# An MLP of two layers on one core: from one fused loop with block products in the second matmul to two phases through memory with block products in both

## The chip, the core and the metric

One NeuronCore of a Trainium2 chip runs the whole kernel. The metric is device time in microseconds (us): the median of several executions of one program. Engines are called by their names in the profile: PE is TensorE (PEld its weight loads), DVE is VectorE, ACT is ScalarE, POOL is GpSimd, SP is SyncE, which here only issues DMAs. SBUF is the on-chip memory of 128 partitions, PSUM holds what matmuls accumulate (8 banks of 512 floats a partition).

## The reference, cut to what matters

Two layers. In each, a token mixer (not touched by the change) adds to x, and then an MLP does:

```python
S, D_MODEL, D_FF, DEPTH = 1024, 1024, 4096, 2
h2 = _rmsnorm(x, norm2_g[l])
x = x + jnp.square(jax.nn.relu(h2 @ w_ff1[l])) @ w_ff2[l]
```

The first matmul multiplies 1024 tokens x 1024 by W1 (1024 x 4096), the second 1024 x 4096 by W2 (4096 x 1024).

## The kernel before

**Precision.** Each factor of a large matmul is split into a high part, a copy rounded to fp32r, and a low part, the rest. `hi*hi + hi*lo + lo*hi` replaces one fp32 product, so each tile of 128 x 128 weights by 512 columns takes three matmuls. High parts are made on ACT (casts), low parts on DVE or POOL (subtracts).

**Block products.** A product of 2x2 blocks is done with seven block products in place of eight. Its price is sums of input blocks (DVE subtracts and adds) and a fixed order in which products are added up.

**Stages of a layer.** Norm and input projection, convolution and attention, recurrence and output projection, and then the MLP. Each begins and ends with a barrier of all engines. The MLP stage first norms and transposes x into `hTh` and `hTl` (`norm_f` on DVE, `norm_hi` on ACT, `norm_t` on PE).

**The fused loop.** The MLP goes over 16 steps p of 256 hidden channels, each with two halves b of 512 tokens. For each (p, b), PE multiplies W1 for step p+1 the plain way (`hidden_part`, L1212: 48 matmuls of 512 columns) in between the seven products of W2 for step p (`product`, L1229: 42 matmuls). So 90 matmuls make a half. ACT applies relu and square (`hidden`, L707, L709), casts W1 (L691), W2 (L700) and u (L722, L723). DVE makes the input sums of u (L1603 to L1609) and of W2 (L1624 to L1630), u's low parts (L1614, L1617), and adds every finished product from PSUM into the resident result xs (`add`, L1592: 128x1024, seven for each half). POOL makes the low parts of W1 (L908) and W2 (L912). SP loads W1 and W2 (L414, L418). Nothing but weights moves during the loop. Step 0 of the first matmul runs ahead, in quarters of 256 columns between the transposes of the norm; PE then waits for the first u.

**What sets the order.** All orders are written by hand. An engine works its instructions off in order, and a wait holds back all that is queued behind it:

```python
def product(p, b, r):
    if r == 0:
        pe.wait_ge(u_lo, l * (2 * HALVES) + (p * 4 + (2 * b + 3)))
    if b == 0:
        pe.wait_ge(m2_lo, l * (7 * CH) + (p * 7 + (r + 1)))
    if r in (1, 3, 4, 5, 6):
        pe.wait_ge(f_acc, base + {1: 1, 3: 3, 4: 4, 5: 5, 6: 7}[r])
```

Of the kernel before, what the change touches and what calls it, by code (L numbers as in the profile page):

```python
# [37 lines left out]
def trunk_kernel(nc, x, wtoken, wstream, rows, norm_g, cols, rope, consts, selector, out):  # L38
    LN_KAPPA = math.log(4.0 * math.sqrt(P))
    es = ExitStack()  # L40
    with es:
# [6 lines left out]
        class Region:  # L48
# [24 lines left out]
        hTh = wide("hTh", [P, KT, S], F32R)  # L73
        hTl = wide("hTl", [P, KT, S], F32R)
# [100 lines left out]
        mf = Region(qk_r.at)  # L175
        raw1 = [mf(f"rawf{a}", [P, D], F32) for a in range(2)]
        raw2 = mf("raw2", [P, 2, D], F32)
        tS = mf("tS", [P, 3, 512], F32)
        w1h = mf("w1h", [P, 2, D], F32R)
        w1l = mf("w1l", [P, 2, D], F32R)  # L180
        uq = [mf(f"uq{b}", [P, 2, 512], F32) for b in range(2)]
        uS = mf("uS", [P, 3, 256], F32)
        w2h = mf("w2h", [P, 7, 512], F32R)
        w2l = mf("w2l", [P, 7, 512], F32R)
        uh0 = mf("uh0", [P, 7, 256], F32R)
        ul0 = mf("ul0", [P, 7, 256], F32R)
# [13 lines left out]
        aD = nc.dram_tensor("aD", [NT, P, 512], F32, kind="Internal").ap()  # L200
        x_t = x.rearrange("o (t p) d -> (o t) p d", p=P)
# [18 lines left out]
        a_gN, a_abs, a_exp, a_ln, a_logf = [sem(f"a_{n}") for n in ("gN", "abs", "exp", "ln", "logf")]  # L220
# [9 lines left out]
        b_sq, b_ss, b_ms, b_rs, b_rc, b_rsn, b_add, b_rq = [sem(f"b_{n}") for n in ("sq", "ss", "ms", "rs", "rc", "rsn", "add", "rq")]  # L230
# [3 lines left out]
        b_qkt, b_qS, b_k, b_kp, b_sc, b_mx, b_nm, b_sk = [sem(f"b_{n}") for n in ("qkt", "qS", "k", "kp", "sc", "mx", "nm", "sk")]  # L234
# [16 lines left out]
        c_num, c_kv, c_up, c_dn, c_dm, c_dx, c_rr, c_r2, c_vv, c_sq, c_v2, c_rs, c_f, c_hn = [  # L251
            sem(f"c_{n}") for n in ("num", "kv", "up", "dn", "dm", "dx", "rr", "r2", "vv", "sq", "v2", "rs", "f", "hn")]
# [3 lines left out]
        f_u, f_rel, f_sq, f_y, f_acc = [sem(f"f_{n}") for n in ("u", "rel", "sq", "y", "acc")]  # L256
        u_sum, u_hi, u_lo = [sem(f"u_{n}") for n in ("sum", "hi", "lo")]
        m1_raw = [sem(f"m1_raw{a}") for a in range(2)]
        m1_hi, m1_lo = sem("m1_hi"), sem("m1_lo")
        m2_raw, m2_sum, m2_hi, m2_lo = [sem(f"m2_{n}") for n in ("raw", "sum", "hi", "lo")]  # L260

        U_AT = (2, 0, 4, 5, 6, 1, 3)
        W_AT = ((1, 0), (0, 0), 0, 1, (1, 512), (0, 512), 2)
        BANK = (2, 0, 4, 0, 4, 0, 0)
        TILE2 = ((0, 0), (0, 0), (2, 512), (0, 512), (0, 512), (2, 512), (2, 0))
# [19 lines left out]
        def _(sp):  # L287
# [14 lines left out]
            with sp.Fori(0, DEPTH) as l:  # L302
# [21 lines left out]
                sp.wait_ge(s_spill, (l + 1) * (16 * NT))  # L324
# [48 lines left out]
                def load_c(j, p, first):  # L373
# [18 lines left out]
                    sp.dma_start(xt[p][:], out_t[i]).then_inc(c_xt[p], 16)  # L392

# [19 lines left out]
                def load_w1(p, a):  # L413
                    sp.dma_start(raw1[a][:], wstream[l, p * 4 + (UB + UC + a)]).then_inc(m1_raw[a], 16)  # L414

                def load_w2(p):
                    for a in range(2):
                        sp.dma_start(raw2[:, a, :], wstream[l, p * 4 + (UB + UC + 2 + a)]).then_inc(m2_raw, 16)  # L418
                load_w1(0, 0); load_w1(0, 1); load_w2(0)
                barrier(sp, p_sp, (p_pe, p_act, p_dve, p_pool), l * PHASES + 3)  # L420

                for a in range(2):
                    sp.wait_ge(m1_lo, l * HALVES + (a + 1))
                    load_w1(1, a)
# [12 lines left out]
                for b in range(2):
                    sp.wait_ge(f_acc, l * (7 * HALVES) + (7 * (HALVES - 1 + b) + 1))
                    for t in range(4):
                        sp.dma_start(out_t[b * 4 + t], xs[:, b * 4 + t, :]).then_inc(s_spill, 16)  # L440
                barrier(sp, p_sp, (p_pe, p_act, p_dve, p_pool), l * PHASES + 4)
            sp.wait_ge(s_spill, (DEPTH + 1) * (16 * NT))


        def w2_from(r):
            if isinstance(W_AT[r], int):
                return tS[:, W_AT[r], :]
            a, c = W_AT[r]
            return raw2[:, a, c:c + 512]
# [12 lines left out]
        def _(act):  # L462
# [29 lines left out]
            with act.Fori(0, DEPTH) as l:  # L492
# [234 lines left out]
                for t in range(NT):  # L727
# [3 lines left out]
                    if t == 4:  # L731
                        hidden_first(0, 0)
# [990 lines left out]
```

## Time and profile before

| | |
|---|---|
| median of 3 runs | 2406.27 us (2405.28 to 2407.17) |
| the profiled execution | 2407.71 us, its span 2405.9 us |
| PE busy | 2279.0 us, 95% of the span |
| DVE busy | 1536.9 us, 64% |
| POOL busy | 827.4 us, 34% |
| ACT busy | 801.7 us, 33% |
| HBM read, written | 138.57 MB, 31.54 MB |

The span runs from the first to the last instruction of one execution. A busy share is an average over all stages. Matmuls are pipelined: the start of one follows the start of the last by less than the duration shown, so PE's pace is read from the distance of starts or from a whole group of matmuls, not from the mean duration.

### The profile page before, as it was taken

Reading aid. Unit: us, or ns where it says so; the run is one execution under the profiler, and the core shown is the slowest. Engines: PE = TensorE matmul, PEld = TensorE weight load, DVE = VectorE, ACT = ScalarE, POOL = GpSimd, SP = SyncE. Lnnn points to the kernel's source line nnn. Section 1 sums busy time; section 2 is a strip of 40 time slices with the busy share of each in tenths; the row PEclk is TensorE's granted clock in tenths of the full one; section 3 lists DMA queues with packets and bytes.
Section 4 is the critical chain, followed back from the end, with each engine's and each line's share of the span. In section 5 each row is a group of like instructions: output and inputs, shape, how many; then the busy total and the mean of one; then the engine's idle time right before and its main releaser. Section 6 shows DMA issues by size and latency. Waiting matters only on the chain.

```text
span 2405.9 us, 36025 instructions
## 1 busy us (share of the span) xinstructions
PE 2279.0 (95%) x12356; PEld 1923.3 (80%) x12356; DVE 1536.9 (64%) x1838; ACT 801.7 (33%) x1436; POOL 827.4 (34%) x641
## 2 busy tenths in 40 slices
PE   6999979988999999999879999799799999999997
PEld 6988868877888888888679888688778888888886
DVE  4048753356777778777740487533567777777876
ACT  4133332233333333333241334322333333333331
POOL 4235421233242424334142453221333424242431
PEclk9999989989999999999989999899899999999999
DMA  6222332202011121211142222322011211112111
GB/s 252 94 70 72 104 110 66 96 18 70 35 52 52 35 70 35 70 35 52 45 150 84 66 86 90 109 66 96 26 63 35 70 35 54 51 35 70 35 52 70
DMA packets 83368, 166.87 MB, mean 69 GB/s; under 512 B 18008, under 2 KB 45272, under 8 KB 83168
## 3 DMA queue, kind: packets, MB, share of 16 engines
q1 hardware_dynamic: 68064, 142.79, 18.0%
q10 hardware_dynamic: 15232, 23.16, 2.7%
q8 instruction: 40, 0.66, 0.1%
q14 instruction: 32, 0.26, 0.0%
HBM read 138.57 MB, written 31.54 MB: 71 GB/s over the span
## 4 chain that ended last, share of the span: by engine, by line
PE 84%; DVE 6%; issue 6%; ACT 2%; POOL 1%; ACTq 1%; DVEq 0%; SPq 0%; POOLq 0%
PE ps L958 29%; PE ps L1229 24%; PE ps L1212 23%; DVE xs L1592 2%; DVE ul L1617 2%; PE ps L1054 1%; PE ps L1130 1%; PE ps L1124 1%; PE ps L1153 1%; PE ps L949 1%; PE ps L1154 1%; DVE y L1278 1%; PE ps L1082 1%; PE ps L1069 1%; PE ps L1126 1%
## 5 line engine op out<-in xcount | busy, mean ns | idle before, releaser
L1592 DVE TENSOR_TENSOR xs<-ps,xs 128x1024 f32<-128x1024 f32 x448 | 546.9, 1221 | 310.1 <-PE ps L1229 307.5
L1229 PE MATMUL ps<-w2h,uh 128*128 128x512 f32 x896 | 356.0, 397 | 35.2 <-DVE xs L1592 19.4
L1212 PE MATMUL ps<-hTh,w1h 128*128 128x512 f32 x960 | 374.2, 390 | 0.0
L1212 PE MATMUL ps<-hTl,w1h 128*128 128x512 f32 x960 | 374.1, 390 | 0.0
L1212 PE MATMUL ps<-hTh,w1l 128*128 128x512 f32 x960 | 374.1, 390 | 0.0
L912 POOL TENSOR_TENSOR w2l<-raw,w2h 128x512 fp32r<-128x512 f32 x128 | 169.1, 1332 | 586.8 <-ACT w2h L700 586.8
L1229 PE MATMUL ps<-w2l,uh 128*128 128x512 f32 x896 | 351.2, 392 | 0.0
L1229 PE MATMUL ps<-w2h,ul 128*128 128x512 f32 x896 | 350.8, 392 | 0.0
L1229 PEld LDWEIGHTS ps<-w2h,uh 128*128 128x128 f32 x896 | 169.3, 189 | 86.6 <-DVE xs L1592 36.3
L912 POOL TENSOR_TENSOR w2l<-tS,w2h 128x512 fp32r<-128x512 f32 x96 | 172.8, 1802 | 183.3 <-ACT w2h L700 183.3
L1212 PEld LDWEIGHTS ps<-hTl,w1h 128*128 128x128 f32 x960 | 180.7, 188 | 38.0
L1212 PEld LDWEIGHTS ps<-hTh,w1h 128*128 128x128 f32 x960 | 180.8, 188 | 37.7
L1212 PEld LDWEIGHTS ps<-hTh,w1l 128*128 128x128 f32 x960 | 180.5, 188 | 37.8
L1229 PEld LDWEIGHTS ps<-w2h,ul 128*128 128x128 f32 x896 | 169.5, 189 | 36.1
L1229 PEld LDWEIGHTS ps<-w2l,uh 128*128 128x128 f32 x896 | 169.7, 189 | 33.8
L908 POOL TENSOR_TENSOR w1l<-rawf,w1h 128x1024 fp32r<-128x1024 f32 x64 | 155.8, 2437 | 99.4 <-ACT w1h L691 95.9
L958 PE MATMUL ps<-whi,hTh 128*128 128x258 f32 x640 | 184.3, 288 | 1.9 <-POOL wlo L834 0.9
L707 ACT ACTIVATE uq<-ps 128x512 f32<-128x512 f32 x120 | 71.8, 599 | 338.4 <-PE ps L1212 335.0
L958 PE MATMUL ps<-wlo,hTh 128*128 128x258 f32 x640 | 181.9, 284 | 0.0
L958 PE MATMUL ps<-whi,hTl 128*128 128x258 f32 x640 | 181.5, 284 | 0.0
L722 ACT CAST uh<-uq 128x1024 fp32r<-128x1024 f32 x64 | 67.3, 1052 | 291.1 <-DVE uS L1609 291.1
L958 PE MATMUL ps<-hTh,whi 128*128 128x512 f32 x384 | 156.0, 406 | 0.0
(198 smaller groups left out, 4295.9 us busy)
## 6 DMA issues: line engine op xcount, KB each, us to landing
raw<-in_wstream SPq DMA_DIRECT2D x104, 512.0 KB, 4.5
rawf<-in_wstream SPq DMA_DIRECT2D x64, 512.0 KB, 4.6
raw<-in_wtoken SPq DMA_DIRECT2D x20, 516.0 KB, 6.1
zD<-zst ACTq DMA_DIRECT2D x80, 129.0 KB, 1.8
xt<-out_y SPq DMA_DIRECT2D x16, 512.0 KB, 3.4
out_y<-xs SPq DMA_DIRECT2D x16, 512.0 KB, 4.0
zq<-zD SPq DMA_DIRECT2D x16, 320.0 KB, 2.7
xs<-in_x ACTq DMA_DIRECT2D x8, 512.0 KB, 11.1
```

Of the source, the lines that this page charges most:

```text
L707: nc.scalar.activation(uq[b][:, a, :], ps[:, bank, :], ACT.Relu).then_inc(f_rel, 1)
L722: nc.scalar.copy(uh[b][:, 0:4, :], uq[b][:].rearrange("p a (h c) -> p (a h) c", c=256)).then_inc(u_hi, 1)
L908: nc.gpsimd.tensor_tensor(w1l[:, a, :], raw1[a][:], w1h[:, a, :].bitcast(F32), ALU.subtract).then_inc(m1_lo, 1)
L912: nc.gpsimd.tensor_tensor(w2l[:, r, :], w2_from(r), w2h[:, r, :].bitcast(F32), ALU.subtract).then_inc(m2_lo, 1)
L949: mm = pe.transpose(ps[:, bank + k // 4, (k % 4) * P:(k % 4) * P + P], ybuf[t % 2][:, k * P:(k + 1) * P], ident[:])
L958: mm = pe.matmul(out_ap, a, b, start=(c == 0), stop=(c == n - 1))
L1054: pe.matmul(ps[0:64, SB + h // 4, m * P:(m + 1) * P], qS[b0:b0 + DH, m * P:m * P + 64], kw0[b0:b0 + DH, :], start=True, stop=True)
L1069: mm = pe.transpose(ps[:, TB + h // 4, (h % 4) * P:(h % 4) * P + P], pr[:, h, :], ident[:])
L1212: mm = pe.matmul(ps[:, 6 + a, :], w, x, start=(c % 24 == 0), stop=(c % 24 == 23))
L1229: mm = pe.matmul(ps[:, BANK[r] + tp, :], u, w[:, r, :], start=(r < 3 and j == 0), stop=(j == 2), skip_group_check=True)
L1592: V.tensor_tensor(y, ps[:, BANK[r]:BANK[r] + 2, :], y, ALU.add).then_inc(f_acc, 1)
L1617: V.tensor_tensor(ul[b][:, 4:7, :], uS[:], uh[b][:, 4:7, :].bitcast(F32), ALU.subtract).then_inc(u_lo, 1)
```

## The change

The MLP becomes two phases. In the **first**, u for all 4096 channels is made and stored to memory; in the **second**, it is loaded again and multiplied by W2. A chunk is 256 hidden channels by all 1024 tokens; there are 16 (j = 0 to 7, c = 0, 1).

First phase. Chunks 0 and 1 are multiplied the plain way (192 matmuls of 256 columns as before, then 96 of 512). The 14 others take seven products of 12 matmuls each, 84 where there were 96. The blocks of hT are summed once (`t_step`: ten DVE operations of 128x2048), and cast and subtracted (`sum_hi` on ACT, `sum_lo` on POOL). W1's blocks are summed for each chunk (`w1_sums`) and their low parts are subtracted on DVE (`w1_lo`); POOL has nothing in this part. Products are added into u by DVE (five adds of 128x512 a chunk), u's sums and splits are made, and SP stores u's high and low parts (`store_u`: 8 DMAs a chunk, 3.67 MB in runs of 1 KB). W1 has one buffer, `raw1`, for the products.

Second phase. Eight groups g of 512 channels: each of the seven products sums two chunks in PSUM before it is added to xs, 168 matmuls a group over two token halves. That makes 14 adds of 128x1024 a group, where the fused loop has 28 for the same channels. SP loads W2 (2.1 MB) and u (7.3 MB) for each group. Xs is stored before the MLP and loaded again, since its space is used. W2's low parts stay on POOL, in pieces of 1024 columns.

Outside the MLP, some semaphores are merged and hT's layout changes, with the same operations. The diff, cut to its core:

```diff
+                sp.wait_ge(m1_lo, l * FM + 8)
+                alone(sp)
+                load_w1(1, 0, raw1)
+                store_u(0, 0)
+                def stream_1(j, c):
+
+                    sp.wait_ge(m1_lo, l * FM + (j * 14 + (7 * (c - STD) + 4 * STD + 7)))
+                    alone(sp)
+                    if c == 0:
+                        load_w1(j, 1, raw1)
+                        store_u(j - 1, 1)
...
+                def phase_1(j, c):
...
+                        hidden(jp, cp, 3, A12, None, f_w, added(l, jp, cp, 5))
+                    w1_hi(j, c, 6)
+                    first_copy(j, c, made(l, j, c, 1))
+                    u_his(jp, cp)
+                    w1_hi(jn, cn, 0); w1_hi(jn, cn, 1); w1_hi(jn, cn, 2)
+                    hidden(j, c, 0, A11, ps[:, 4 * s, :], f_m, made(l, j, c, 2))
+                    w1_hi(jn, cn, 3)
+                    hidden(j, c, 1, A22, None, f_w, added(l, j, c, 3))
+                    w1_hi(jn, cn, 4)
+                    hidden(j, c, 2, A21, None, f_w, added(l, j, c, 4))
+                    w1_hi(jn, cn, 5)
...
+                    for pos, (r, bank, first) in enumerate(((1, 0, True), (6, 1, True), (5, 2, True), (2, 0, False), (7, 3, True), (3, 2, False), (4, 3, False))):
+                        pe.wait_ge(m1_lo, made(l, j, c, r))
+                        if r in (2, 3, 4):
+                            pe.wait_ge(f_w, added(l, j, c, {2: 1, 3: 2, 4: 3}[r]))
...
+                def product_2(g, b, r, first):
...
+                    if r in (6, 7, 3, 4):
+                        pe.wait_ge(y_acc, n + POS2[{6: 1, 7: 6, 3: 5, 4: 7}[r]] + 1)
...
+                t_step(0, raw_of(1), H[12], H[11], SUB)
+                t_step(1, tf[1][:, 0], L[12], L[11], SUB)
+                t_step(2, raw_of(1), raw_of(1), tf[1][:, 0], ALU.add)
+                t_step(3, raw_of(2), H[22], raw_of(1), SUB)
+                t_step(4, raw_of(2), raw_of(2), L[22], ALU.add)
+                u_sums(0, 0)
+                u_los(0, 0, 0)
+                t_step(5, raw_of(4), H[21], raw_of(2), SUB)
+                t_step(6, raw_of(4), raw_of(4), L[21], ALU.add)
+                u_los(0, 0, 1)
+                w1_sums(1, 0)
+                dve.wait_ge(f_m, l * FM + 6)
+                t_step(7, Z[0], H[22], H[12], SUB)
+                t_step(8, Z[1], L[22], L[12], SUB)
+                t_step(9, Z[1], Z[1], Z[0], ALU.add)
+                for pos in range(5):
+                    w1_lo(1, 0, pos)
+                def phase_1(j, c):
...
+                        dve.wait_ge(f_m, made(l, jp, cp, 4))
+                        up = uf[1 - c % 2][:, A12, :]
+                        V.tensor_tensor(up, ps[:, (4 - o) + 3, :], up, ALU.add).then_inc(f_w, 1)
+                    u_sums(jp, cp)
...
+                    w1_lo(j, c, 6)
+                    dve.wait_ge(f_m, made(l, j, c, 6))
+                    dve.wait_ge(f_m1, l * (CH - STD) + (j * 2 + (c - 1)))
+                    V.tensor_tensor(u[:, A12, :], ps[:, o + 1, :], u[:, A12, :], ALU.add).then_inc(f_w, 1)
+                    u_los(jp, cp, 0)
...
+                    V.tensor_tensor(u[:, A22, :], ps[:, o + 2, :], u[:, A12, :], ALU.add).then_inc(f_w, 1)
+                    w1_sums(jn, cn)
+                    w1_lo(jn, cn, 0); w1_lo(jn, cn, 1)
+                    u_los(jp, cp, 1)
+                    w1_lo(jn, cn, 2)
...
+                    V.tensor_tensor(u[:, A22, :], ps[:, o + 3, :], u[:, A22, :], ALU.add).then_inc(f_w, 1)
+                    w1_lo(jn, cn, 3); w1_lo(jn, cn, 4)
+                    dve.wait_ge(f_m, made(l, j, c, 3))
+                    V.tensor_tensor(u[:, A21, :], ps[:, o + 2, :], u[:, A12, :], ALU.add).then_inc(f_w, 1)
+                    w1_lo(jn, cn, 5)
...
+                w2_sums(0, 1)
+                u_sums(LAST, 1)
+                add(0, 0, 1, True)
+                u_los(LAST, 1, 0)
+                add(0, 0, 5, True)
...
+                def half_1(g, first, more):
+                    add(g, 1, 1, first)
                     if more:
...
+                        w2_sums(g + 1, 0)
+                    add(g, 1, 5, first)
                     if more:
...
+                        w2_sums(g + 1, 1)
+                    for r in (6, 3, 7, 2, 4):
+                        add(g, 1, r, first)
```

`made` and `added` are the counts by which a product of a chunk is finished, and an add is done. Products run in the order 1, 6, 5, 2, 7, 3, 4 in the first phase (`pos` 0 to 6 of `w1_hi` and `w1_lo` follow it) and 1, 5, 6, 3, 7, 2, 4 in the second.

## Rows read from the trace of the kernel before

**Rows 1.** The page: busy us, share of the span, instructions of two engines.

```profile
PE 2279.0 (95%) x12356; PEld 1923.3 (80%) x12356; DVE 1536.9 (64%) x1838; ACT 801.7 (33%) x1436; POOL 827.4 (34%) x641
```

**Rows 2.** Busy time by stretch: PE, PEld, DVE, ACT, POOL, then clock, DMA share, GB/s.

```profile
540.90:548.70 7.80, 0.00 (x0) 0.00 (x0) 4.86 (x4) 4.90 (x8) 3.54 (x3) 0.63 0.37 134
548.70:1184.50 635.80, 627.42 (x2736) 513.68 (x2736) 487.27 (x462) 218.46 (x317) 228.92 (x135) 1.00 0.14 46
```

**Rows 3.** The chain of waits in order of time: start us, us, what.

```profile
548.71 2.92 PE ps L1229 x6
551.63 2.14 PE ps L1212 x6
553.77 1.36 PE ps L1229 x6
...
1184.52 11.95 PE ps L1229 x42
```

**Rows 4.** Groups by line and shape: busy us, mean ns, idle before.

```profile
L1592 DVE TENSOR_TENSOR xs<-ps,xs 128x1024 f32<-128x1024 f32 x448 | 546.9, 1221 | 310.1 <-PE ps L1229 307.5
L1624 DVE TENSOR_TENSOR tS<-raw 128x512 f32<-128x512 f32 x32 | 21.8, 682 | 0.0
L1614 DVE TENSOR_TENSOR ul<-uq,uh 128x1024 fp32r<-128x1024 f32 x64 | 77.8, 1216 | 2.2 <-ACT uh L722 2.2
L700 ACT CAST w2h<-raw 128x512 fp32r<-128x512 f32 x128 | 79.3, 623 | 92.7 <-PE ps L1229 89.7
L722 ACT CAST uh<-uq 128x1024 fp32r<-128x1024 f32 x64 | 67.3, 1052 | 291.1 <-DVE uS L1609 291.1
L709 ACT ACTIVATE uq<-uq 128x512 f32<-128x512 f32 x120 | 75.9, 632 | 3.8
L912 POOL TENSOR_TENSOR w2l<-raw,w2h 128x512 fp32r<-128x512 f32 x128 | 169.1, 1332 | 586.8 <-ACT w2h L700 586.8
L908 POOL TENSOR_TENSOR w1l<-rawf,w1h 128x1024 fp32r<-128x1024 f32 x64 | 155.8, 2437 | 99.4 <-ACT w1h L691 95.9
```

**Rows 5.** DVE in order of time, 533 to 542 us.

```profile
533.29 1.23 DVE L1284 TENSOR_TENSOR hTl<-ps,hTh 128x1024 fp32r<-128x1024 f32 x1 [2.24 <-ACT hTh L483]
534.43 0.68 DVE L1624 TENSOR_TENSOR tS<-raw 128x512 f32<-128x512 f32 x1
535.03 0.69 DVE L1625 TENSOR_TENSOR raw<-raw 128x512 f32<-128x512 f32 x1
...
537.95 1.51 DVE L1603 TENSOR_TENSOR uS<-uq 128x256 f32<-128x256 f32 x1
539.38 1.51 DVE L1604 TENSOR_TENSOR uq<-uq 128x256 f32<-128x256 f32 x1
540.82 1.48 DVE L1607 TENSOR_TENSOR uS<-uS,uq 128x256 f32<-128x256 f32 x1
```

**Rows 6.** POOL in order of time, the same stretch.

```profile
535.85 3.33 POOL L912 TENSOR_TENSOR w2l<-tS,w2h 128x512 fp32r<-128x512 f32 x2 [19.02 <-ACT w2h L700]
539.14 2.88 POOL L912 TENSOR_TENSOR w2l<-raw,w2h 128x512 fp32r<-128x512 f32 x2
```

**Rows 7.** DMA issues, whole run: count, KB each, median us to landing.

```profile
rawf<-in_wstream SPq DMA_DIRECT2D x64, 512.0 KB, 4.6
```

**Rows 8.** One line's instructions, L414: durations of an issue, min/median/max ns.

```profile
L414 SPq DMA_DIRECT2D rawf<-in_wstream x64: 332/333/333, 468.5 to 2293.8; - x64
DMA to landing us min/median/max: 3.1/4.6/6.9
```

**Rows 9.** DMA queues, 60 to 150 us: packets, MB, share of 16 engines.

```profile
q10 hardware_dynamic: 4319, 3.96, 12.9%
```

**Rows 10.** DMA queues, 600 to 700 us.

```profile
q1 hardware_dynamic: 1255, 4.55, 13.2%
```

More of the change, by code:

```diff
@@ L392, in load_c @@
                     sp.dma_start(xt[p][:], out_t[i]).then_inc(c_xt[p], 16)
+                    if not (first or (isinstance(j, int) and i < 2)):
+                        sp.dma_start(out_t[i - 2], xs[:, i - 2, :]).then_inc(s_spill, 16)
                 def unit_c(k):
@@ new lines, in first_copy, with u_his @@
+                def first_copy(j, c, count):
+                    act.wait_ge(f_m, count)
+                    act.wait_ge(u_lst, l * (64 * CH) + (j * 128 + 64 * (c - 1)))
+                    nc.scalar.copy(uf[c % 2][:, A12, :], ps[:, 4 * (c % 2), :]).then_inc(f_m1, 1)
+                def u_his(j, c):
+                    for part in range(2):
+                        act.wait_ge(u_sum, l * (4 * CH) + (j * 8 + (4 * c + (3, 4)[part])))
+                        if part == 0 and not (isinstance(j, int) and j == 0 and c == 0):
+                            act.wait_ge(u_hst, l * (64 * CH) + (j * 128 + 64 * c))
+                        if part == 0:
+                            act.wait_ge(f_sq, l * (4 * CH) + (j * 8 + (4 * c + 4)))
+                        i0, i1 = PARTS[part]
+                        nc.scalar.copy(uh[:, i0:i1, :], uf[c % 2][:, i0:i1, :]).then_inc(u_hi, 1)
@@ L931, in _ @@
+                with pool.Fori(0, GR) as g:
+                    for r in ORD2:
+                        w2_lo(g, r)
                 barrier(pool, p_pool, (p_pe, p_sp, p_dve, p_act), l * PHASES + 4)
@@ new lines, in product_1 @@
+                def product_1(r, bank, first, last):
+                    xh, xl = right(r)
+                    s = SLOT[r]
+                    for k in range(4):
+                        h_, l_ = w1s[:, s, 0, k * P:k * P + P], w1s[:, s, 1, k * P:k * P + P]
+                        for i, (w, x) in enumerate(((h_, xh), (h_, xl), (l_, xh))):
+                            mm = pe.matmul(ps[:, bank, :], w, x[:, k, :], start=(first and k == 0 and i == 0), stop=(k == 3 and i == 2),
+                                           skip_group_check=True)
+                    mm.then_inc(f_m, 1)
@@ L1248, in _ @@
+                for b in range(2):
+                    for r in ORD2:
+                        product_2(0, b, r, True)
+                alone(pe)
+                with pe.Fori(1, GR) as g:
+                    for b in range(2):
+                        for r in ORD2:
+                            product_2(g, b, r, False)
                 barrier(pe, p_pe, (p_act, p_sp, p_dve, p_pool), l * PHASES + 4)
@@ new lines, in _, with w2_sums @@
+                phase_1(1, 0); phase_1(1, 1)
+                with dve.Fori(2, LAST) as j:
+                    phase_1(j, 0); phase_1(j, 1)
+                phase_1(LAST, 0)
+                def w2_sums(g, part):
+                    n = l * (4 * GR) + g * 4
+                    b11, b12, b21, b22 = [raw2[:, :, a, c:c + 512] for a in range(2) for c in (0, 512)]
+                    if part == 0:
+                        dve.wait_ge(m2_raw, l * (64 * GR) + (g * 64 + 64))
+                        V.tensor_tensor(tS[0][:], b12, b11, ALU.subtract).then_inc(m2_sum, 1)
@@ L1634, in _ @@
[L1634 to L1645 removed]
+                        V.tensor_tensor(tS[2][:], b21, tS[1][:], ALU.subtract).then_inc(m2_sum, 1)
```

778 lines of the change are left out of this document (475 added, 303 removed).

## The prediction

> **What bounds the kernel now.** The page comes first: PE is busy 95% of the span, DVE 64% [rows 1], so the first question is how much PE time the change saves, and the second who then falls behind. Next the busy time by stretch: in the fused loop PE shows 627.4 of 635.8 us at full clock, DMA 0.14 [rows 2]. The true pace stands in the chain of waits: six matmuls of 512 columns take 1.36 us, so one takes 0.2267 us [rows 3]. The loop and its last 42 matmuls are 2784 matmuls, 631.1 us; they take 635.8 + 11.95 = 647.8 us [rows 2, 3]. So PE loses only 16.6 us a layer there, and 8 us ahead of it, when it waits for the first u [rows 2]. The DVE adds behind the products take 1.221 us each and wait on PE, not the reverse [rows 4]. PE bounds the MLP; DVE is near behind.
>
> **Two habits of DVE and POOL** decide the rest. From DVE's and POOL's rows of 534 to 542 us: while POOL rests, DVE's 128x512 operations on SBUF start 0.60 us apart (0.68 long). Once POOL has work queued, every DVE operation on SBUF, even of 256 columns, takes 1.5 us, because the two take turns, one whole instruction each [rows 5, 6]. Adds that read PSUM are not held: 448 of them average 1.221 us [rows 4]. So in the first phase, where POOL rests, DVE runs clean; at the start of the MLP and in the second phase it does not.
>
> **The change, part by part** (per layer; both layers are alike).
>
> *Matmuls.* 14 chunks take 84 in place of 96: 168 fewer, 168 x 0.2267 = 38.1 us less. W2's count stays (8 x 168 = 1344). The 16.6 us that the loop loses now goes too: -54.7 us together. What follows is paid against it.
>
> *Start of the products.* PE has 96 plain matmuls (21.8 us) after the quarters, until 540.7 + 21.7 = 562.4 us on the clock of before. The first product needs `w1_lo(1, 0, 0)`, which stands on DVE behind nine more things. DVE is free at 534.5 [rows 5]. A column costs 1.05 ns (0.68 us at 512, 1.22 at 1024 [rows 4]), so 2048 columns take 2.28 us. Ten `t_step`s 22.8; u_sums 2.7; two u_los 1.75 + 2.28; w1_sums 2.7; the low part 0.7: 32.9 us. POOL's pieces of 2048 columns are 4.7 us (1.33 at 512, 2.44 at 1024 [rows 4]); three of the four stand in DVE's way, each with a turn: 14.1. Waits for ACT's cast of u and the rest of POOL's last plain piece add 2. That makes 583.6, a gap of 21 us in place of 8: +13.3 us. Without the turns it would be 7 us, -1. After the 8 us gap PE's first twelve matmuls took 2.92 + 2.14 us, not 2.72 [rows 3]: a restart costs 2.3 us; it was inside the 16.6, so it is added again: +2.3.
>
> *First phase, the middle.* PE needs 84 x 0.2267 = 19.0 us a chunk. DVE's own work is 20 operations of 512 columns (5 adds, 4 u_sums, 4 w1_sums, 7 w1_lo) at 0.60 to 0.65, and u_los of 1536 and 2048 columns, 3.9 us: 17 us. ACT has 13. All fit, but they form a ring, since there is one `raw1`: the load of chunk n+1 may start only when `w1_lo` of chunk n is through. Round the ring, from a load's issue to the next: two issues at 0.33 [rows 8] and 4.6 to landing [rows 7], 5.0; w1_sums 2.5; two w1_lo 1.2; u_los of 2048 2.2; w1_lo 0.6; add (the one that product 4 waits for) 0.65; ACT relu, square, cast 0.63 + 0.63 + 0.62 and handing over, 1.95 [rows 4]; w1_lo 0.7; add 0.6; ACT the same 1.95; w1_lo 0.7; add 0.6; u_sums 2.5; w1_lo 0.6. Sum 21.7 us. So PE stops before product 4 of each chunk for 2.7 us; 12 chunks: +32.4. The cover, if the ring were open, would be DVE's own 17 us: 0. If a load takes the longest seen, 6.9 us [rows 8], it is 12 x 5.0 = +60. I take the ring with the median, as the load runs with no other ahead of it: the stores of the chunk before come behind it in the queue.
> The Trainium skill (DMA: Bandwidth & Descriptors, Bandwidth) gives 6.15 us for 1 MB, on another issuing engine. By it each ring would be 1.15 us longer, the kernel 28 us slower than forecast. The rows here have 3.1 to 6.9 with median 4.6 for half a MB, two in flight [rows 8].
>
> *SP and DMA.* SP gets 8 more issues a chunk, 2.7 us of 21.7; nothing urgent is queued behind them. Packets of about 1 KB take 0.129 x 16 x 90 / 4319 = 43 ns [rows 9]; 3584 a chunk over 16 engines, 9.6 us. W1's 256 packets at 0.132 x 16 x 100 / 1255 = 168 ns [rows 10] are 2.7 us. 12.3 of 19.0 us: hidden. Second phase: 9.4 MB a group at 4.55 MB / 13.2 us = 345 GB/s [rows 10], 27.3 of 38.1 us: hidden, with loads issued 27 us ahead. The xs round trip sits beside the recurrence and the last chunk: 0.
>
> *Turn from first to second phase.* DVE's row ahead of the first add into xs is w2_sums, u_sums of the last chunk, and then between adds u_los; POOL makes seven low parts in the same time, in turns. Product 4 of the last chunk waits about 3 us (DVE stands behind W2's first load), product 6 of group 0 waits for the add of product 1: 3 us with no turns, 12 with one at each DVE operation. Nearest row: the same mix at 535 to 542 us, with turns at each [rows 5, 6]. I take 10, bounds 0 and 20.
>
> *Second phase.* Adds halve, so in the first half of tokens PE runs clean. In the second half, DVE has add(1), two w2_sums of 1024, add(5), two w2_sums, add(6). POOL starts on W2's low parts just then (a part's space is free when its product is done). Product 3 may start 5.3 us after product 1 ends and needs add(5): 1.2 + 1.2 + one POOL turn 2.4 + 1.2 + 1.2 = 7.2 us: 1.9 late. Product 7 needs add(6), behind the other two sums and another POOL turn: 2.2 more. 7 groups x 4.1 = +28.7; with POOL always yielding 0.
>
> *Sum:* -54.7 + 13.3 + 2.3 + 32.4 + 10 + 28.7 = +32.0 us a layer, +64 in all. Against the profiled execution, 2407.7 us, that is 2472; the median lies 1.4 lower: 2470.
>
> **Rivals.**
> *The rings are open* (faster). If ACT and DVE hand over sooner or the load lands in under 2.3 us of its 5.0, the first phase loses nothing, and if POOL does not take its turn between two DVE sums, the second neither. Against it: turns in rows 5 and 6; for it: only 2.7 of 21.7 us must go. Both gone: 2470 - 65 - 57 = 2348; one of the two gone: near 2410. The sign turns where start, ring, turn and second phase together cost 54.7 us a layer; I have them at 86.7.
> *DMA becomes the bound* (slower still). Per group 9.4 MB in 42.2 us need 223 GB/s. Should the u loads and stores run at 200 GB/s, a group would take 47 us: +5 x 8 x 2 = 80, and 2550. Against it: 345 GB/s, and 0.14 share now.
> *The ring is worse*: loads compete with u's stores and take 6.9 us: 2470 + 55 = 2525. The slow part is the same, only its size differs.
> *The change does not do what it says* (matmul counts unchanged): not open, the counts follow from the code.
>
> **Numbers.** Forecast (a loss in start, ring and second phase of the sizes above, 2440 to 2500): 0.45. Worse ring 0.10, DMA bound 0.04: slower. Rings partly open: 0.16, 2380 to 2430, of which 0.05 is within 0.2% (4.8 us, about what a measurement can tell), 0.03 slower and 0.08 faster. Rings open, 2330 to 2380: 0.25. So faster 0.33, same 0.05, slower 0.62. The forecast's own range is 2440 to 2500; the range of 8 in 10 reaches down to 2350 and up to 2520, leaving out some 0.1 on each side.
>
> **What would show it.** A product of the first phase (its line after the change) in steps of 2.72 us, and a chunk every 21.7 us with PE idle ahead of product 4, released by a DVE add; first-phase DVE operations at 0.68 us with POOL idle. A gap of 21 us after the plain matmuls, released by DVE. In the second phase PE waits of about 2 us, twice a group, released by the xs add, and w2_sums averaging well over 1.22 us. DMA share near 0.6 in both. The prediction is wrong if chunks come every 19 us, or if groups take 38; it is wrong in mechanism if PE waits for DMA.

## The result, and the profile after

The changed kernel takes 2528.71 us (median of 4 runs, 2526.84 to 2532.16); the kernel before, on the same chip, 2405.99. The ratio is 1.0511, with a 95% interval of 1.0493 to 1.0529: slower by 5.1%, 122.7 us. The forecast was 2470, the range 2350 to 2520. The measured time lies 9 us above the range. The sign was right, and the loss was twice what was forecast.

The page after (answers to [rows 1]; busy us, share of the span, instructions):

```profile
PE 2254.0 (89%) x12020; PEld 1892.9 (75%) x12020; DVE 1493.8 (59%) x1828; ACT 856.4 (34%) x1444; POOL 714.9 (28%) x489
```

PE has 336 matmuls fewer, as the change says, and its busy share fell from 95% to 89%. No engine took its place: DVE is at 59%. So the time went into waits, and into stretches at a lower clock behind them. The stretches of layer 0 (columns as in [rows 2]): the start, 13 chunks of the first phase by products, the last chunk, group 0 of the second phase, and six groups behind it.

```profile
560.11:578.83 18.72, 0.01 (x1) 0.00 (x1) 18.65 (x10) 3.28 (x6) 8.85 (x2) 0.60 0.19 63
578.80:876.80 298.00, 265.92 (x1088) 213.96 (x1089) 219.23 (x289) 162.45 (x235) 4.57 (x1) 0.94 0.61 206
876.80:902.20 25.40, 20.87 (x84) 16.80 (x83) 16.41 (x17) 11.74 (x15) 7.81 (x2) 0.90 0.69 264
902.20:969.90 67.70, 47.72 (x176) 37.79 (x175) 40.29 (x27) 16.82 (x18) 29.74 (x11) 0.83 0.87 328
969.90:1220.00 250.10, 231.87 (x1009) 188.15 (x1008) 149.01 (x108) 43.62 (x42) 112.12 (x43) 1.00 0.62 227
```

A chunk takes 298.0 / 13 = 22.9 us (PE needs 19.0); from the second on it is 22.5 to 22.6. Groups behind the first take 41.7 us (PE needs 38.1), but group 0 takes 67.7.

**The start.** PE in order of time: the plain matmuls end at 560.1, and the first product waits 18.7 us for a low part that DVE makes.

```profile
554.74 5.38 PE L1168 MATMUL ps<-hT,w1s 128*128 128x512 f32 x23
578.83 5.49 PE L1430 MATMUL ps<-hT,w1s 128*128 128x512 f32 x12 [18.71 <-DVE w1s L1868]
```

DVE in the same stretch (first three rows) and POOL (the fourth): a DVE operation of 2048 columns that takes 2.29 us takes 6.66 beside POOL's pieces, and a sum of 512 columns takes 4.98.

```profile
555.75 2.29 DVE L1876 TENSOR_TENSOR tf<-tf,hT 128x2048 f32<-128x2048 f32 x1
557.96 6.66 DVE L1849 TENSOR_TENSOR uf<-uf,uh 128x2048 fp32r<-128x2048 f32 x1
564.54 4.98 DVE L1855 TENSOR_TENSOR sS<-rawf 128x512 f32<-128x512 f32 x1
```
```profile
555.79 13.17 POOL L1125 TENSOR_TENSOR tT<-tf,tT 128x2048 fp32r<-128x2048 f32 x2 [7.34 <-DVE tf L1876]
```

**The first phase.** The chain of waits around the ring, from one load's issue (793.07) to another's (815.58), both of `rawf`, W1's single buffer:

```profile
793.07 0.14 SPq L460
...
793.93 4.78 DMA rawf<-in_wstream
798.73 0.14 DVE sS L1855
...
805.36 0.61 DVE uf L1929
806.02 8.49 PE ps L1430 x36
...
814.81 0.70 DVE w1s L1868
815.58 0.13 SPq L460
```

Load, sums, low parts, an add, and the low part that lets the next load go: 22.5 us. This turn of the ring passes over 36 matmuls; in the turns between (the one at 771 us is such) the chain goes over DVE's adds and ACT's relu, square and cast instead, and takes as long. Before product 4 PE stands still for 0.45 to 4.1 us a chunk, some 3.3 and 1.7 by turns, 2.4 on the mean. Behind a gap of 3 us PE runs at half clock for a moment (clock is the third number from the end; 0.50 is 1.2 of 2.4 GHz):

```profile
783.50:786.50 3.00, 2.98 (x7) 2.40 (x8) 1.73 (x3) 1.76 (x3) 0.00 (x0) 0.50 1.02 338
...
790.00:795.00 5.00, 5.00 (x24) 4.10 (x23) 3.06 (x6) 4.51 (x6) 0.00 (x0) 1.00 0.12 25
```

**The turn.** PE in order of time, from the last chunk into the second phase: four waits, 24.5 us.

```profile
899.52 5.49 PE L1430 MATMUL ps<-tT,w1s 128*128 128x512 f32 x12 [4.53 <-DVE uf L1985]
...
920.51 24.54 PE L1478 MATMUL ps<-w2s,uk 128*128 128x512 f32 x96 [9.82 <-DVE xs L1963]
953.15 4.57 PE L1478 MATMUL ps<-w2s,uk 128*128 128x512 f32 x12 [8.10 <-DVE xs L1963]
959.78 5.52 PE L1478 MATMUL ps<-w2s,uk 128*128 128x512 f32 x16 [2.06 <-DVE xs L1963]
```

All are put down to DVE. DVE's own rows tell two stories. The 9.8 us is an add queued behind the last chunk's sums of u, which take 2.8 us each in turns with POOL. The 8.1 us is an add queued behind a sum that waits 8.7 us for a DMA, W2's second load:

```profile
910.98 2.84 DVE L1836 TENSOR_TENSOR uf<-uf 128x512 f32<-128x512 f32 x1
...
916.67 2.65 DVE L1841 TENSOR_TENSOR uf<-uf 128x512 f32<-128x512 f32 x1
919.25 1.21 DVE L1963 TENSOR_TENSOR xs<-ps,xs 128x1024 f32<-128x1024 f32 x1
...
949.60 1.23 DVE L1945 TENSOR_TENSOR tS<-raw 128x1024 f32<-128x1024 f32 x1 [8.73 <-DMA raw<-in_wstream]
```

And the chain of waits tells why that load is late. It is issued from 937.2 on, behind the eight stores of the last chunk (L476, L482), whose issues took SP 0.39 to 3.36 us each; an issue took 0.33 in [rows 8]. SP was late before them, too: it had waited until 916.5 us, by an explicit wait in the code ahead of u's load, for stores of the chunk before to land (the first row). No run takes that wait away.

```profile
909.14 7.39 DMA uD<-uf
...
920.91 0.39 SPq L476
...
921.34 2.53 SPq L476
...
935.31 1.52 SPq L482
...
937.17 0.98 SPq L508
...
940.78 8.80 DMA raw<-in_wstream
949.60 0.06 DVE tS L1945
```

**The second phase** loses 3.6 us a group (41.7 less 38.1), 3.0 of it in two waits; forecast 4.1. A sum of 1024 columns beside POOL takes 3.42 us, not 1.22, and the add behind it is late:

```profile
993.91 3.42 DVE L1946 TENSOR_TENSOR raw<-raw 128x1024 f32<-128x1024 f32 x1
997.26 1.21 DVE L1963 TENSOR_TENSOR xs<-ps,xs 128x1024 f32<-128x1024 f32 x1
```
```profile
998.52 3.01 PE L1478 MATMUL ps<-w2s,uk 128*128 128x512 f32 x12 [1.49 <-DVE xs L1963]
1003.10 1.19 PE L1478 MATMUL ps<-w2s,uk 128*128 128x512 f32 x4 [1.56 <-DVE xs L1963]
```

### The profile page after: what moved, and what is told of

Its sections match the earlier page's. It is cut to its first block, busy times and chain, and to the rows that moved or that the text cites. A ratio compares the mean times of both kernels' runs of the same rounds, so it can differ in the third digit from the quotient of the medians.

```text
span 2526.9 us, 36612 instructions
## 1 busy us (share of the span) xinstructions
PE 2254.0 (89%) x12020; PEld 1892.9 (75%) x12020; DVE 1493.8 (59%) x1828; ACT 856.4 (34%) x1444; POOL 714.9 (28%) x489
## 4 chain that ended last, share of the span: by engine, by line
PE 58%; DVE 15%; issue 12%; DMA 6%; SPq 4%; ACT 3%; DVEq 1%; ACTq 1%; POOL 1%; POOLq 0%
PE ps L1168 27%; PE ps L1478 18%; DMA rawf<-in_wstream 5%; PE ps L1430 4%; DVE w1s L1868 2%; SPq L476 2%; DVE uf L1849 2%; DVE xs L1963 2%; DVE tS L1949 1%; ACT w1s L849 1%; PE ps L1263 1%; DVE uf L1835 1%; ACT uf L863 1%; SPq L482 1%; PE ps L1159 1%
## 5 line engine op out<-in xcount | busy, mean ns | idle before, releaser
L1478 PE MATMUL ps<-w2s,uk 128*128 128x512 f32 x2688 | 629.3, 395 | 75.2 <-DVE xs L1963 75.2
L1478 PEld LDWEIGHTS ps<-w2s,uk 128*128 128x128 f32 x2688 | 510.5, 191 | 194.3 <-DVE xs L1963 87.9
L1963 DVE TENSOR_TENSOR xs<-ps,xs 128x1024 f32<-128x1024 f32 x224 | 273.9, 1223 | 269.6 <-PE ps L1478 268.1
L1430 PE MATMUL ps<-hT,w1s 128*128 128x512 f32 x1344 | 321.3, 395 | 38.3 <-DVE w1s L1868 37.4
L1430 PE MATMUL ps<-tT,w1s 128*128 128x512 f32 x1008 | 273.3, 430 | 73.5 <-DVE uf L1929 64.4
L1430 PEld LDWEIGHTS ps<-hT,w1s 128*128 128x128 f32 x1344 | 257.8, 192 | 95.1 <-DVE w1s L1868 38.3
L1430 PEld LDWEIGHTS ps<-tT,w1s 128*128 128x128 f32 x1008 | 208.6, 209 | 131.0 <-DVE uf L1929 75.4
L1168 PE MATMUL ps<-hT,whi 128*128 128x512 f32 x768 | 245.7, 401 | 0.0
L1168 PE MATMUL ps<-whi,hT 128*128 128x258 f32 x1280 | 239.8, 287 | 2.2 <-DVE hT L1524 1.4
L1168 PEld LDWEIGHTS ps<-whi,hT 128*128 128x128 f32 x1280 | 202.0, 191 | 4.3 <-issue 3.5
L944 ACT CAST w2s<-raw 128x1024 fp32r<-128x1024 f32 x64 | 67.2, 1050 | 389.2 <-PE ps L1478 324.4
L1168 PEld LDWEIGHTS ps<-hT,whi 128*128 128x128 f32 x768 | 140.6, 188 | 32.4 <-issue 1.4
L881 ACT CAST uh<-uf 128x1536 fp32r<-128x1536 f32 x64 | 105.4, 1695 | 21.7 <-DVE uf L1838 19.4
```

The source lines that it names most:

```text
L881: nc.scalar.copy(uh[:, i0:i1, :], uf[c % 2][:, i0:i1, :]).then_inc(u_hi, 1)
L944: nc.scalar.copy(w2s[r][:, 0], w2_from(r)).then_inc(m2_hi, 1)
L1168: mm = pe.matmul(out_ap, a, b, start=(c == 0), stop=(c == n - 1))
L1430: mm = pe.matmul(ps[:, bank, :], w, x[:, k, :], start=(first and k == 0 and i == 0), stop=(k == 3 and i == 2), skip_group_check=True)
L1478: mm = pe.matmul(ps[:, bank + tp, :], u, w2s[r][:, w, k, :], start=(r in (1, 2, 5) and k == 0 and i == 0), stop=(k == 1 and i == 2), skip_ ...
L1963: V.tensor_tensor(y, ps[:, bank:bank + 2, :], y, ALU.add).then_inc(y_acc, 1)
```

## The experiments

Each is the changed kernel (2528.7 us) with one edit. The kernel before took 2405.3 to 2407.3 us beside them.

**1. The ring opened: a second slot for product 4's weights.** The last low part of a chunk then doesn't wait until product 4 of the chunk before has left the slot.

```diff
+        def slot_of(r, c):
+            return 6 + c % 2 if r == 4 else SLOT[r]
-                        act.wait_ge(f_m, made(l, j, c - 1, r))
+                        act.wait_ge(f_m, made(l, j, c - (2 if r == 4 else 1), r))
```

(The cast and the low part of the seventh product move to the end of the list made ahead.)

> The changed kernel with product 4's W1 block in two slots by turns (slot 7 is empty after the plain chunks), so that its cast and its low part come at the end of the phase before, not behind the next one's sums; the load of the next W1 then starts about 4 us earlier, while adds and sums run. Ring theory (the chunk is as long as the chain load, sums, lows, adds, casts: 22.6 us): the load and 3.7 us of VectorE work leave the chain, VectorE's own 17 us and its hand-overs with ScalarE remain, so a chunk takes 19.8 us, 2.8 us less for 13 chunks and 2 layers: 2528.7 - 73 = 2456. Rival, memory traffic (chunks are long because 3.7 MB of stores and the load share the DMA engines): the load starts earlier but lands as late as now, a chunk stays over 22 us, 2520 to 2530. Second rival, clock (the half-rate stretches after each 3 us gap are a cost of their own): with the gaps under 1 us the clock in the first phase rises from 0.94 to 1.00 in either case where the gaps go; the chunk cannot then get shorter than the 19.8 above.

Measured: 2458.88 us, ratio 1.0226 (1.0209 to 1.0243); 69.8 us less. The loads of W1, SP in order of time (start us, us):

```profile
710.39 0.99 SPq L464 DMA_DIRECT2D rawf<-in_wstream  x2
730.38 0.98 SPq L464 DMA_DIRECT2D rawf<-in_wstream  x2
750.14 0.99 SPq L464 DMA_DIRECT2D rawf<-in_wstream  x2
```

19.9 us apart, where they were 22.6. PE's gaps are 0.45 and 0.63 us. The traffic is the same, so it was not memory that held the chunks at 22.6: the ring was.

**2. W1's low parts on GpSimd** (all but the first product chunk's): the part of the change that lets GpSimd rest in the first phase, undone.

```diff
+                w1_lo(1, 1)
+                with pool.Fori(2, LAST + 1) as j:
+                    w1_lo(j, 0); w1_lo(j, 1)
                 with pool.Fori(0, GR) as g:
```

> The changed kernel with the low parts of W1 in the first phase on GpSimd (all but those of the first product chunk); this undoes the part of the change that lets GpSimd rest. VectorE loses 7 operations of 0.60 us a chunk, GpSimd gets 7 of 1.33 us. Ring theory with turns: the ring gets rid of 3.8 us of lows on VectorE, and gets GpSimd's low parts at 1.33 and turns of 1.3 us with w1_sums, u_sums and u_los in their place, at least five: a chunk of 23 to 25 us, 2540 to 2590. Rival, VectorE's load is what counts: a chunk of 20 us, 2460.

Measured: 2461.54 us, ratio 1.0241 (1.0224 to 1.0258); 67.2 us less, and loads 19.5 us apart. A miss: I expected 2540 to 2590, since the turns would cost more than they give; the time is that of the rival, 2460. The turns are there; DVE in order of time:

```profile
729.38 1.78 DVE L1849 TENSOR_TENSOR uf<-uf 128x512 f32<-128x512 f32 x1
731.09 1.77 DVE L1851 TENSOR_TENSOR uf<-uf 128x512 f32<-128x512 f32 x1
```

A sum takes 1.77 us in place of 0.69. But the seven low parts no longer stand in DVE's row between the adds, and DVE adds from PSUM while POOL makes one (0.68 us at 723.91, not held). The ring now runs over POOL. It waits for the first cast of the new W1, makes the seven low parts, and the next load goes (SP's row); DVE enters only by its sums and its turns:

```profile
718.82 1.69 POOL L1147 TENSOR_TENSOR w1s<-rawf,w1s 128x512 fp32r<-128x512 f32 x1 [5.94 <-ACT w1s L849]
...
730.58 1.73 POOL L1147 TENSOR_TENSOR w1s<-rawf,w1s 128x512 fp32r<-128x512 f32 x1
732.64 0.98 SPq L460 DMA_DIRECT2D rawf<-in_wstream  x2
```

With one slot and a closed ring, the place in DVE's queue was worth more than its speed. So some 67 us hang on where the low parts of W1 are made, as long as the ring is closed. They are not a second loss beside the 70 us of run 1: both runs bring the loads from 22.6 us to below 20, and run 11 has the two together.

**3. SP's order at the turn**: the stores of the last chunk behind the loads of group 1.

```diff
-                store_u(LAST, 1)
                 def stream_2(g, first):
                     load_w2(g + 1)
...
+                    if first:
+                        store_u(LAST, 1)
```

> The changed kernel with the stores of the last chunk's u (3.7 MB) issued behind the loads of group 1, not ahead of them; nothing reads them before group 7. Theory: VectorE's add of product 5 in group 0 stands behind W2's sums, which wait for W2's second load, which is queued on SyncE's queue behind those stores (issued from 920.9 to 936.8 us). With the stores moved the gaps of 8.1 and 2.1 us at 945 and 958 us shrink to the 3 us that every group has: 7 us a layer, 2515. Rival, the waits come from VectorE and GpSimd taking turns there: the gaps stay, 2529.

Measured: 2519.62 us, ratio 1.0482 (1.0465 to 1.0500); 9.1 us less. In group 0 the waits of 8.1 and 2.1 us became 1.49 and 1.56, like those of every other group. That shows SP's order as their cause. But part came back one group later (the two last rows), since W2's third load now stands behind the stores:

```profile
945.90 3.01 PE L1480 MATMUL ps<-w2s,uk 128*128 128x512 f32 x12 [1.49 <-DVE xs L1965]
...
989.31 4.61 PE L1480 MATMUL ps<-w2s,uk 128*128 128x512 f32 x12 [3.19 <-DVE xs L1965]
995.95 14.37 PE L1480 MATMUL ps<-w2s,uk 128*128 128x512 f32 x55 [2.02 <-DVE xs L1965]
```

**4. W2's sums earlier**: the sums for group g+1 in the first half of group g, where POOL is quiet.

```diff
                 with dve.Fori(1, GR - 1) as g:
                     for r in ORD2:
                         add(g, 0, r, False)
+                        if r == 7:
+                            w2_sums(g + 1, 0)
+                        if r == 2:
+                            w2_sums(g + 1, 1)
```

> The changed kernel with W2's sums for the next group made in the first token half, for groups 1 to 6, not between the first two adds of the second half. Theory of the second phase: PE's two waits of 1.5 us and the slow matmuls around them in each group come from the adds of products 5 and 6 standing behind two sums each and a GpSimd turn. Moved, a group takes 38.1 us in place of 41.7 for six groups: 3.6 x 6 x 2 = 43 us less, 2486. Rival, loads of u (9.4 MB a group) or W2's low parts on GpSimd hold the pace: a group stays near 41.7, 2525 to 2530.

Measured: 2486.84 us, ratio 1.0341 (1.0324 to 1.0359); 41.9 us less. Behind group 0 PE doesn't wait any more:

```profile
961.80:1240.00 278.20, 275.06 (x1212) 227.47 (x1212) 151.60 (x126) 47.50 (x45) 111.41 (x47) 1.00 0.62 225
```

**5. The clock alone**: twelve matmuls whose result nobody reads fill PE's hole before product 4, in the third to the thirteenth of the 14 chunks that are done by products.

```diff
+                        if r == 4 and not (isinstance(j, int) and j == 1):
+                            for _ in range(12):
+                                pe.matmul(ps[:, (4 - o) + 1, :], w1s[:, 7, 0, 0:P], b_at_h[22][:, 0, :], start=True, stop=True)
```

> PE gets twelve matmuls of 512 columns of work whose result nobody reads, ahead of its wait for the add that product 4 needs, in chunks 2 to 14 of each layer; everything else is as after the change. Ring theory: PE stands still 2.5 us a chunk on the mean there (3.3 and 1.7 in turns) for an add that DVE makes, and the ring (load, sums, low parts, adds, ACT) does not pass through PE's pace. Twelve matmuls of 512 columns are 2.7 us at full clock, so they fill the hole: loads stay 22.6 us apart, the time stays at 2529 within 15 us (in the chunks with the small hole PE may come up to 1 us late), and the granted clock, 0.50 to 0.61 behind each hole now, stands at 1.00 through the phase. Rival (the clock is a cost of its own, since PE at half clock after each hole is what delays the next product): with the holes filled the clock stays up and the chunk gets shorter, by up to 1.5 us a chunk, 40 us in all: 2490.

Measured: 2526.98 us, ratio 1.0498 (1.0482 to 1.0515). The clock of the phase went from 0.94 to 0.98, the time by 2 to 3 us (against the kernel before, the ratio fell by 0.0013, which is within the intervals):

```profile
578.80:876.80 298.00, 284.09 (x1212) 230.23 (x1212) 218.25 (x289) 161.21 (x232) 4.58 (x1) 0.98 0.60 203
```

The half clock behind each gap is a mark of the waits, and costs nothing that the runs can tell in the first phase as long as the ring is closed: PE has 12 matmuls a chunk to give away there.

**6. Adds of group 0 among the sums of u**, with SP's order of run 3.

```diff
                 w2_sums(0, 1)
-                u_sums(LAST, 1)
                 add(0, 0, 1, True)
-                u_los(LAST, 1, 0)
                 add(0, 0, 5, True)
+                u_sums(LAST, 1, (0, 1))
+                add(0, 0, 6, True)
+                u_sums(LAST, 1, (2,))
```

> The order of SP at the turn as in the run with the stores behind the loads (2519.6), and on DVE the first five adds into xs of group 0 stand between the last chunk's four sums of u instead of behind them. Theory: the wait of 9.8 us in group 0 is an add queued behind four sums that take 2.8 us each in turns with GpSimd; it shrinks to under 3 us, and since what is put off is needed only by the last chunk's stores, 7 us a layer are won over that run: 2505. Rival (the low parts on GpSimd or the product itself end last there, so the wait only moves to the next product, or to the last chunk's u in group 7): 2515 to 2525.

Measured: 2524.19 us, ratio 1.0489 (1.0473 to 1.0505): a miss of the 2505 expected, and inside the rival's 2515 to 2525. The 9.8 us wait shrank to 1.04, but in the second half of group 0 a wait of 8.35 us stands:

```profile
919.22 14.06 PE L1480 MATMUL ps<-w2s,uk 128*128 128x512 f32 x60 [1.04 <-DVE xs L1968]
...
944.97 5.49 PE L1480 MATMUL ps<-w2s,uk 128*128 128x512 f32 x12 [8.35 <-DVE xs L1968]
```

Behind the 9.8 us wait stood another: PE, now sooner, meets the sum that waits for W2's second load. DVE's row: `tS<-raw` at 941.42, 7.88 us idle for the DMA.

**7. The start: hT's low parts on DVE**, so that POOL is quiet.

```diff
-                sum_lo(0, 1); sum_lo(1, 2)
-                sum_lo(2, 4)
-                sum_lo(3, 3)
...
+                sum_lo(0, 1)
                 u_sums(0, 0)
...
+                w1_lo(1, 0, 0); w1_lo(1, 0, 1); w1_lo(1, 0, 2)
+                sum_lo(2, 4)
+                sum_lo(3, 3)
```

(The first group of lines is POOL's, the others DVE's.)

> The four low parts of hT's summed blocks (128x2048 each) are subtracted on DVE instead of GpSimd, which is then quiet once its part of the plain chunks is done. Turns theory: at the start of the products DVE loses 14 us to GpSimd's four long pieces, and the same four cost it 4 x 2.3 = 9.1 us when it makes them itself, of which the last two (4.6 us) stand behind the low parts that the first product waits for; the gap of 18.7 us shrinks by 14.1 - 4.6 = 9.5 at most, and some of it goes into the wait for the first products that need those blocks: 5 to 9 us a layer, 2511 to 2519. Rival (what GpSimd does beside DVE is nearly free, as the run with W1's low parts on GpSimd said): the gap grows by the 4.6 us or more: 2535 to 2545.

Measured: 2513.75 us, ratio 1.0444 (1.0428 to 1.0460); 15.0 us less. The gap went from 18.7 to 10.0 us with more work on DVE:

```profile
570.47 4.88 PE L1427 MATMUL ps<-hT,w1s 128*128 128x512 f32 x12 [10.02 <-DVE w1s L1865]
```

**8. All parts together** (the edits of runs 1, 4, 6 and 7).

> All together: two slots for product 4's weights, so that the last low part of a chunk doesn't wait for the product before; stores of the last chunk behind the loads of the second phase's group 1; adds among the last sums; W2's block sums of the next group made during the first half of a group; the start's low parts on DVE. If the gains add up: 2529 - 70 (spare slot) - 26 (turn: 9 for the order of loads, 15 for the adds) - 42 (second phase) - 14 (start) = 2377, faster than the kernel before (2406) by 1.2%. If they overlap (a wait taken away shows another that ends just behind it), 2390 to 2420.

Measured: 2399.49 us (8 runs), ratio 0.9972 (0.9962 to 0.9983): just faster than the kernel before, by 7 us, and 22 us behind the sum of the parts. PE's waits at the turn remained and grew: 8.3 us in group 0, 11.9 in group 1, both for an add behind a sum that waits for W2's load.

**9. The turn once more**, against the changed kernel: run 6, with the stores one group later still, and in group 0 the sums for group 1 behind later adds.

```diff
+                    if first:
+                        for r in ORD2:
+                            add(g, 1, r, first)
+                            if r == 6:
+                                w2_sums(g + 1, 0)
+                            if r == 3:
+                                w2_sums(g + 1, 1)
+                        return
```

> The turn from first to second phase alone, once more: the first adds of group 0 between the last chunk's sums of u (as in the run with turn adds, 2524), the last chunk's stores on SP only behind W2's load for group 2, and in group 0 the block sums of W2 for group 1 behind the third and fourth add of the second half instead of behind the first and second. Theory: in that run the wait only moved to an add that stood on DVE behind a sum waiting for W2's second load (8.35 us, with 1.1 behind it, and 2.3 more in group 1, where W2's third load stood behind the stores). The load lands some 18 us after its issue, as it stands behind 4 MB of xs and u. With the sums put behind adds whose products are done sooner, PE waits under 2 us there: 9 to 11 us a layer are won, 2504 (2500 to 2508). Rival (the low parts on GpSimd for group 1 then come too late, and PE waits for them at the start of group 1): no gain, 2520 to 2530.

Measured: 2499.73 us, ratio 1.0387 (1.0370 to 1.0405); 29.0 us less than the changed kernel. What is left there beyond the usual two waits is one of 5.5 us, for an add behind two sums in turns with POOL. These sums are late themselves: shortly before them DVE had stood still for 2.87 us until a piece of xs had landed and for 2.65 us until W2's second load had:

```profile
955.20 5.09 PE L1482 MATMUL ps<-w2s,uk 128*128 128x512 f32 x15 [5.46 <-DVE xs L1970]
```

**10. All parts with this turn** (the edits of runs 1, 4, 7 and 9; in group 1 the sums for group 2 also stand in the second half).

> The run with all parts (2399.5) with the same mending of the turn, and W2's sums made in the first half of a group from group 2 on only. There PE stood still for 8.3 + 1.2 us in group 0 and 11.9 us in group 1 of each layer, all for an add queued behind a sum that waits for a load of W2. If those go but for 2 us: 2399.5 - 2 x 19.4 = 2361, faster than the kernel before by 1.9%. Rival (the low parts for groups 1 and 2 end last then): 2375 to 2395.

Measured: 2374.96 us (2371.92 to 2377.22), ratio 0.9864 (0.9848 to 0.9881): faster than the kernel before by 1.4%, though 14 us short of what I expected, and at the near end of the rival's 2375 to 2395. The 11.9 us wait in group 1 is gone (1.45 and 1.29 are left), but of the one in group 0 there remain 5.4 us, as in run 9. Its page, and the stretches of layer 0 (the first phase, and what lies behind group 0's waits; the stretch between has the clock 0.96 and a DMA share of 0.97):

```profile
PE 2217.7 (93%) x12020; PEld 1872.6 (79%) x12020; DVE 1432.4 (60%) x1836; ACT 859.3 (36%) x1444; POOL 639.6 (27%) x481
```
```profile
570.79:856.82 286.03, 271.73 (x1165) 219.88 (x1165) 234.10 (x307) 173.46 (x249) 6.29 (x2) 0.99 0.69 235
...
906.63:1180.87 274.24, 271.50 (x1188) 223.78 (x1188) 149.04 (x123) 45.14 (x43) 111.07 (x47) 0.99 0.64 236
```

The parts add up: 69.8 + 41.9 + 29.0 + 15.0 = 155.7 us less than the changed kernel, and together they gave 2528.7 - 2375.0 = 153.7. That it fits so closely is in part luck, since run 10 leaves run 4's edit out in group 1, and its turn still waits for data.

**11. The same with W1's low parts on GpSimd** (edit of run 2).

> The same with W1's low parts of chunks 3 to 15 on GpSimd instead of DVE. With the second slot a chunk takes about 20.1 us in place of PE's 19.0; with these low parts on GpSimd and one slot it took 19.5. If DVE's queue is what is left of the ring: 19.2 us a chunk, 0.9 x 13 x 2 = 23 us less than the run before in this list, 2338. Rival (turns: DVE's SBUF sums and GpSimd's low parts alternate, and with the ring open DVE's own sum of a chunk, 13 us and 9 turns, ends last): no gain or up to 20 us slower, 2361 to 2381.

Measured: 2374.62 us (2370.13 to 2383.14), ratio 0.9861 (0.9845 to 0.9877): the same time, where I expected 2338, and inside the rival's 2361 to 2381. Where the ring is open, the move that gave 67 us gives nothing; PE's gaps before product 4, behind the first chunk, are 0.7 to 1.7 us in its first phase, in place of 0.4 to 0.6. That fits the rival's turns.

## Why the prediction was right, and where it was wrong

**Right in mechanism, three times of four.** All that PE saves is paid back in waits for DVE, at the four places that were named, and every wait that the profile shows there is released as the prediction said: by `w1_lo` at the start, by an add before product 4, by adds into xs in the second phase. Runs 1, 4, 7 and 9 took them away or shortened them one by one. At the turn, though, a good part of the loss has causes that the prediction did not have. The rival that DMA bounds the second phase fell: 0.62 of the DMA engines' time in groups 1 to 6, and 41.7 us a group, not 47. The open rings, to which 0.25 went, didn't come by themselves.

Step by step, per layer, measured less forecast:

| step | forecast | measured | difference |
|---|---|---|---|
| start: the first product | at 583.7 us | at 578.8 us, behind a gap of 18.7 (forecast 21.3) that begins 2.3 us sooner | -4.9 |
| first phase, 13 chunks | 247.5 + 32.4: PE's 19.04 each, and 2.7 in twelve (a restart apart) | 298.0, 18.1 more, of which the restart's 2.3 was in the forecast | +15.8 |
| turn: last chunk and group 0, above PE's 19.0 + 38.1 and group 0's usual 4.1 | 10 | 93.1 - 57.1 - 4.1 = 31.9 | +21.9 |
| groups behind group 0 | 42.2 each, six groups | 41.7 each | -3.1 |

Together +29.7 us, in two layers 59.4; 2528.7 - 2470 = 58.7. The cut between first phase and turn at 876.8 us lies inside the thirteenth chunk's last product, which ends at 878.6; by that end, 1.9 us more belong to the first phase (+17.7) and less to the turn (+20.0).

The rival of a worse ring named 2525, close to the 2528.7 measured. That is chance: its load of 6.9 us was 4.78 for the data, and more than half of what the forecast lacked lies outside the ring.

**The step that failed most is the turn:** "I take 10, bounds 0 and 20". It held only the turns between DVE and POOL, and of these the middle value; the 9.8 us wait is of that kind, and "12 with one at each DVE operation" was the one to take (3 + 12 = 15; the two waits are 4.5 + 9.8 = 14.3). What it lacked is SP: "nothing urgent is queued behind them" was said of the stores in the first phase, and I never asked it of the last chunk's. W2's second load stands behind them, a sum waits for the load, an add stands behind the sum, and a product behind the add. Run 3 shows SP's order as the cause of 7.1 us of waits in group 0 (8.10 + 2.06 became 1.49 + 1.56), of which 2.2 came back in group 1; 9.1 / 2 = 4.6 us a layer reached the time. Run 9, with DVE's order too, gives 14.5 us a layer. A third part of the turn is no wait: PE's four waits are 24.5 us of the 36.0 above PE's need, and the other 11.5 go with a clock of 0.90 and 0.83 (the matmuls behind the four waits take 9.3 us longer than at 0.2267 each). Twelve matmuls behind the 4.5 us wait took 5.49 us and not 2.72. Here PE has work without a ring to wait for, so I read it as a cost; the prediction priced one restart in all. That was not tested by itself, since run 5 filled holes in the first phase only. The DMA engines are full here, too (0.87, 328 GB/s in group 0), so what the DMA rival says may hold for some 50 us, where stores, u, xs and W2 come together. Run 10 still has a share of 0.97 there, and DVE waits for data in it; how much of what is left that costs is open.

**The ring was mis-sized, and the first chunk left out.** The twelve chunks behind the first took 22.5 us each, forecast 21.7: 9.4 us a layer. Most of it is the load. I had 5.0 us from its issue to landing, though the two rows that I named add up to 5.3 (2 x 0.33 + 4.6); the chain shows 0.86 for the two issues with what stands between them and 4.78 for the data, 5.6. The rest of the ring was right: 22.5 - 5.6 = 16.9 us, forecast 21.7 - 5.0 = 16.7. By the Trainium skill (DMA: Bandwidth & Descriptors, Bandwidth) 1 MB takes 6.15 us when GpSimd issues it, and the prediction said that the ring would then be 1.15 longer. The trace lies between, 0.6 above my term. The other part is the first chunk by products: it took 29.6 us (578.8 to 608.4), and I had 19.0 and the restart's 2.3, 8.2 less. PE waited 0.45 and 4.10 us in it, and twice twelve matmuls took 5.49 us.

**The turns** were right, and somewhat deeper than the rows of before showed: one whole POOL instruction for each DVE instruction, so a sum of 256 columns takes 1.5 us beside pieces of 512 columns [rows 5], and one of 512 takes 2.8 beside 1024 and 5.0 beside 2048 (the start). The Trainium skill (SBUF — State Buffer, Who interferes with whom) says that a DVE instruction with two SBUF inputs contends with a GpSimd instruction that reads SBUF, and calls the ports that the two share an exclusive lock; the trace agrees (4.98 us against 0.69, while an add from PSUM took 1.21 at 919.25 beside a POOL piece). By that rule alone I expected run 2 to be slower. It was 67 us faster, so the rule tells the price of a turn, and not who is on the path.

**Clock.** The restart of 2.3 us that I charged at the start was 2.8 us (twelve matmuls in 5.49 us). In the first phase the clock fell behind every gap of 3 us, but run 5 shows that this costs nothing to speak of as long as the ring, not PE, sets the pace.

## What to carry to other kernels

Before a transfer or a sum is put ahead of something in an in-order queue, follow that queue past the seam between two phases: there the stores of the last turn and the loads of the next stand in one row, and a wait of DVE for data becomes a wait of PE for an unrelated add. Where a ring of load, sums and products is closed by one buffer or one slot, price the ring and not the engines: one more slot for a 512-column tile gave 70 us here, and with it the choice between DVE and GpSimd no longer mattered. Sums beside a busy GpSimd took three to seven times their own duration here (1.22 to 3.42 us; 0.69 to 2.8 and 4.98), so put them in the stretch where it rests.

## What the runs showed of the hardware that was not expected

- An issue on SP can take long itself. The issues of the last chunks' stores (L476) took 0.39 to 6.17 us each, median 2.94 (layer 0, from 891 us on), in place of 0.33 [rows 8], while the DMA engines were nearly full (a share of 0.87 in group 0). A late landing then has two causes, and SP's row shows which.
- Filling PE's holes with twelve idle matmuls a chunk raised the granted clock from 0.94 to 0.98 over 298 us and left the time about where it was (2528.7 us before, 2527.0 with them).
- Longer POOL pieces beside short DVE operations are the worst mix: a DVE sum of 512 columns took 4.98 us beside POOL's 2048 columns, seven times its 0.69.
